# Two buffers for an expert block's result, and its store moved behind the gathers of the next block

### What does this kernel compute?

```python
def hier_moe(x, norm_w, w_group, w_expert, w_gate, w_up, w_down):
    h = rmsnorm(x, norm_w).reshape(n_tok, d)
    ...
    # tokens sorted by expert, each expert's list padded to blocks of 128 rows
    xb = h_pad[buf_tok].reshape(n_blocks, MOE_BLOCK, d)

    def expert_block(args):
        xblk, e = args
        return (jax.nn.silu(xblk @ w_gate[e]) * (xblk @ w_up[e])) @ w_down[e]

    yb = lax.map(expert_block, (xb, blk_eid)).reshape(n_rows, d)
    yb = yb * buf_w[:, None]
    out = jnp.zeros((n_tok + 1, d), yb.dtype).at[buf_tok].add(yb)[:n_tok]
```

### Which lines change?

`y` and `target_now` become two buffers each, chosen by the parity of the expert (not of the block), with one semaphore `y_stored` for each and a run-time count of the stores into each. POOL's step g now gathers both halves of block g+1 and then stores `y` number g, where it stored `y` number g-1 between the two gathers. POOL reads the packed block counts ahead of the first gathers. To make room, one of six early tiles of `x` in the last stage moves into a buffer that is free by then.

```diff
-        target_now = m.sb("target_now", [P, 1], I32)
+        target_now = [m.sb(f"target_now{s}", [P, 1], I32) for s in range(2)]
...
-        y = m.sb("y", [P, D])
+        y = [m.sb(f"y{s}", [P, D]) for s in range(2)]
...
+        y_stored = [m.plain(f"y_stored{s}") for s in range(2)]
...
+        def expert_blocks(eng, each, before=None, words=None, stored=None):
+
+            if words is None:
+                words = block_counts(eng)
             first = 0
             for e in range(E):
                 n = (words[e // PACK] // PACK_BASE ** (e % PACK)) % PACK_BASE
...
                 first = nc.snap(first + n)
+                if stored:
+                    stored.add(e, n)
...
+        class Stored:
+            def __init__(self):
+                self.by = [1, 1]
+
+            def before(self, e, b):
+                return self.by[e % 2] + b
+
+            def add(self, e, n):
+                self.by[e % 2] = nc.snap(self.by[e % 2] + n)
...
-            def name_targets(i):
-                if not (isinstance(i, int) and i == -2):
-                    pool.wait_ge(y_stored, nth_stored(i - 1))
+            def name_targets(i, s, before=None):
+
+                if before is not None:
+                    pool.wait_ge(y_stored[s], nth_dma(before - 1))
                 pool.wait_ge(listed, nth(i - 2))
...
             def each(e, b, g, n):
...
                 name_rows(0, column, g + 1)
                 gather(0, g + 1)
-                name_targets(g - 1)
-                store_y(g - 1)
                 name_rows(1, column, g + 1)
                 gather(1, g + 1)
                 keep_list(column, g + 1)
-
+                name_targets(g, e % 2, stored.before(e, b))
+                store_y(g, e % 2)
+
+            stored = Stored()
+            words = block_counts(pool)
             pool.wait_ge(sources_set, 1)
...
-            name_targets(-2)
-            store_y(-2)
+            for s in range(2):
+                name_targets(s - 2, s)
+                store_y(s - 2, s)
...
-            def take_y(i):
+            def take_y(i, s, before):
                 act.wait_ge(y_ps_done, nth(i))
-                act.wait_ge(y_stored, nth_stored(i - 1))
+                act.wait_ge(y_stored[s], nth_dma(before - 1))
                 act.wait_ge(listed, nth(i - 2))
...
             def each(e, b, g, n):
                 take_aT(g)
-                take_y(g)
+                take_y(g, e % 2, stored.before(e, b))
                 take_rows(g + 1, 0)
```

More of the change, by code:

```diff
@@ L1248, in experts, with block_counts @@
         aT_ps_done, aT_hi_done, aT_lo_done = m.sem("aT_ps_done"), m.sem("aT_hi_done"), m.sem("aT_lo_done")
-        y_ps_done, y_done, y_stored = m.sem("y_ps_done"), m.sem("y_done"), m.plain("y_stored")
+        y_ps_done, y_done = m.sem("y_ps_done"), m.sem("y_done")
+        y_stored = [m.plain(f"y_stored{s}") for s in range(2)]
         all_stored = m.plain("all_stored")
         block = m.block()
[L1253 to L1260, removed]
+        def block_counts(eng):
+            return [eng.value_load(k.blocks[0:1, w:w + 1], min_val=0, max_val=PACK_BASE ** PACK - 1)
+                    for w in range(E // PACK)]
+        def expert_blocks(eng, each, before=None, words=None, stored=None):
+            if words is None:
+                words = block_counts(eng)
             first = 0
@@ L1309, in _ @@
             pool.memset(by_block[:, 0:LAG, 1], 0)
-            pool.memset(y[:], 0.0)
+            for s in range(2):
+                pool.memset(y[s][:], 0.0)
             pool.memset(rows[:], 0.0)
@@ L1335, in keep_list, with store_y @@
                 pool.tensor_copy(by_block[:, bass.ds(g + LAG, 1)], lists[:, bass.ds(column, 1)]).then_inc(listed, 1)
-            def name_targets(i):
-                if not (isinstance(i, int) and i == -2):
-                    pool.wait_ge(y_stored, nth_stored(i - 1))
+            def name_targets(i, s, before=None):
+                if before is not None:
+                    pool.wait_ge(y_stored[s], nth_dma(before - 1))
                 pool.wait_ge(listed, nth(i - 2))
                 stand(pool)
-                pool.tensor_copy(target_now[:].unsqueeze(1), by_block[:, bass.ds(i + (LAG - 2), 1), 0:1])\
+                pool.tensor_copy(target_now[s][:].unsqueeze(1), by_block[:, bass.ds(i + (LAG - 2), 1), 0:1])\
                     .then_inc(target_set, 1)
-            def store_y(i):
+            def store_y(i, s):
                 pool.wait_ge(target_set, nth(i + 2))
@@ L1348, in store_y @@
                 stand(pool)
-                pool.indirect_dma_start(y_rows, bass.IndirectOffsetOnAxis(target_now[:].bitcast(U32), 0),
-                                        y[:], None, bounds_check=2 * T - 1, oob_is_err=False).then_inc(y_stored, DMA)
+                pool.indirect_dma_start(y_rows, bass.IndirectOffsetOnAxis(target_now[s][:].bitcast(U32), 0),
+                                        y[s][:], None, bounds_check=2 * T - 1, oob_is_err=False)\
+                    .then_inc(y_stored[s], DMA)
             def each(e, b, g, n):
@@ L1368, in _ @@
             keep_list(0, 0)
-            name_targets(-2)
-            store_y(-2)
+            for s in range(2):
+                name_targets(s - 2, s)
+                store_y(s - 2, s)
             pool.wait_ge(sources_set, 2)
[L1372 to L1375, removed]
+            blocks = expert_blocks(pool, each, words=words, stored=stored)
+            for i in range(2):
+                name_targets(blocks + i, i, stored.by[i])
+                store_y(blocks + i, i)
             for b in range(2):
                 pool.wait_ge(rows_in[b], nth_dma(blocks))
-            pool.wait_ge(y_stored, nth_stored(blocks + 1))
+            for s in range(2):
+                pool.wait_ge(y_stored[s], nth_dma(stored.by[s]))
             stand(pool)
@@ L1392, in take_aT @@
                     .then_inc(aT_hi_done, 1)
-            def take_y(i):
+            def take_y(i, s, before):
                 act.wait_ge(y_ps_done, nth(i))
-                act.wait_ge(y_stored, nth_stored(i - 1))
+                act.wait_ge(y_stored[s], nth_dma(before - 1))
                 act.wait_ge(listed, nth(i - 2))
                 stand(act)
-                nc.scalar.activation(y[:].rearrange("p (b c) -> p b c", b=2), ps[:, Y:Y + 2], ACT.Copy,
+                nc.scalar.activation(y[s][:].rearrange("p (b c) -> p b c", b=2), ps[:, Y:Y + 2], ACT.Copy,
                                      scale=by_block[:, bass.ds(i + (LAG - 2), 1), 1].bitcast(F32))\
@@ L1436, in each @@
                 take_rows(g + 1, 1)
-            blocks = expert_blocks(act, each, before)
+            stored = Stored()
+            blocks = expert_blocks(act, each, before, stored=stored)
             take_aT(blocks)
-            for i in (blocks, blocks + 1):
-                take_y(i)
+            for i in range(2):
+                take_y(blocks + i, i, stored.by[i])
         @block.vector
@@ L1632, in __init__ @@
         m = Memory(nc, ctx, "finish_early")
-        self.x = m.sb("x", [P, self.TILES, D])
+        own = m.sb("x", [P, self.TILES - 1, D])
+        self.x = [own[:, t] for t in range(self.TILES - 1)] + [carry.src0[:].rearrange("p k t -> p (k t)")]
         self.gain = m.sb("gain", [P, D])
@@ L1648, in load @@
         for t in range(self.TILES):
-            sp.dma_start(self.x[:, t], x_dram[t * P:(t + 1) * P, :]).then_inc(self.x_in[t], DMA)
+            sp.dma_start(self.x[t], x_dram[t * P:(t + 1) * P, :]).then_inc(self.x_in[t], DMA)
 def lru(nc, k, x_dram, y_rows, early, carry, out_early, w_out, w_in, conv_w, conv_b, w_r, b_r, w_i, b_i, lam, yT_dram):
@@ L2094, in finish @@
         x_late = m.sb("x_late", [P, NT - XD, D])
-        x = [early.x[:, t] if t < XD else x_late[:, t - XD] for t in range(NT)]
+        x = [early.x[t] if t < XD else x_late[:, t - XD] for t in range(NT)]
         y_late = m.sb("y_late", [P, YD - YE, 2, D])
```

### Where does the old version spend its time?

One profiled execution on the slowest core, in us unless ns is written; L12 is line 12 of the kernel. 1 busy time (PEld: TensorE's weight loads), 2 busy tenths in 40 slices (PEclk: granted clock), 3 DMA queues, 4 the chain that ended last, 5 costly groups with the idle time before them and its releaser, 6 DMA issues. The chain is left out here.

```text
span 2942.3 us, 41984 instructions
## 1 busy us (share of the span) xinstructions
PE 2619.7 (89%) x12246; PEld 2102.5 (71%) x12246; DVE 1797.8 (61%) x3161; ACT 1667.7 (57%) x2286; POOL 607.7 (21%) x797
## 2 busy tenths in 40 slices
PE   6999999999799589999995999999699599999970
PEld 4878878788688467777773888888588477777750
DVE  4655645455455557466554788887466577555647
ACT  5656656555344356466553777777444376555643
POOL 0000000000011245455450000000011255545530
PEclk9999999999899799999996999999899799999995
DMA  3322322242344469678767455542344488757859
GB/s 111 105 94 80 115 92 81 87 150 66 117 145 156 161 206 313 228 239 290 258 223 250 143 187 171 193 167 84 125 157 150 161 301 307 264 197 256 271 220 383
DMA packets 388258, 536.90 MB, mean 182 GB/s; under 512 B 42352, under 2 KB 312944, under 8 KB 384000
## 3 DMA queue, kind: packets, MB, share of 16 engines
q1 hardware_dynamic: 353104, 457.23, 47.0%
q0 software_dynamic: 32688, 69.29, 6.5%
q10 hardware_dynamic: 2304, 8.39, 0.7%
HBM read 449.32 MB, written 122.22 MB: 194 GB/s over the span
## 5 line engine op out<-in xcount | busy, mean ns | idle before, releaser
L1448 DVE TENSOR_TENSOR experts_gu_lo<-carry_raw,experts_gu_hi 128x1024 fp32r<-128x1024 f32 x256 | 296.5, 1220 | 49.4 <-ACT experts_gu_hi L1407 45.2
L1328 POOL DMA_INDIRECT experts_rows<-h_rows,experts_source_now x194 | 269.0, 1386 | 278.1 <-PE experts_ps L1500 129.4
L118 PE MATMUL experts_ps<-experts_gu_hi,experts_hT_hi 128*128 128x512 f32 x760 | 317.0, 417 | 0.7 <-issue 0.7
L119 PE MATMUL experts_ps<-experts_gu_lo,experts_hT_hi 128*128 128x512 f32 x760 | 301.2, 396 | 0.0
L120 PE MATMUL experts_ps<-experts_gu_hi,experts_hT_lo 128*128 128x512 f32 x760 | 300.2, 395 | 0.0
L1459 DVE TENSOR_TENSOR experts_hT_lo<-experts_ps,experts_hT_hi 128x512 fp32r<-128x512 f32 x194 | 133.4, 688 | 245.9 <-ACT experts_hT_hi L1386 243.3
L1407 ACT ACTIVATE experts_gu_hi<-carry_raw 128x1024 fp32r<-128x1024 f32 x256 | 250.3, 1057 | 32.4 <-DMA carry_raw<-in_moe_w_up 21.9
L963 POOL MEMSET route_empty<- 128x512 int32 x2 | 1.1, 549 | 1279.9 <-POOLq L160 1279.9
L118 PE MATMUL route_ps<-route_w_hi,route_src_hi 128*128 128x512 f32 x512 | 208.7, 408 | 32.5 <-DVE route_w_lo L1031 32.5
L1399 ACT ACTIVATE experts_y<-experts_ps,experts_by_block 128x1024 f32<-128x1024 f32 x99 | 110.7, 1119 | 214.4 <-DMA y_rows<-experts_y,experts_target_now 214.3
L1500 PE MATMUL experts_ps<-ident,experts_rows 128*128 128x128 f32 x776 | 122.3, 281 | 96.7 <-DMA experts_rows<-h_rows,experts_source_now 96.5
(11 more groups left out here) (339 smaller groups left out, 6766.6 us busy)
## 6 DMA issues: line engine op xcount, KB each, us to landing
carry_raw<-in_moe_w_gate SPq DMA_DIRECT2D x64, 1024.0 KB
carry_raw<-in_moe_w_up SPq DMA_DIRECT2D x64, 1024.0 KB
ahead_wd_raw<-in_moe_w_down SPq DMA_DIRECT2D x64, 1024.0 KB
gla_w_raw<-in_gla_w_in SPq DMA_DIRECT2D x32, 1024.0 KB, 7.6
ahead_wd_raw<-in_lru_w_in SPq DMA_DIRECT2D x32, 1024.0 KB, 8.3
gla_w_raw<-in_gla_w_in SPq DMA_DIRECT2D x32, 512.0 KB
x_rows<-route_x_new SPq DMA_DIRECT2D x32, 512.0 KB
h_rows<-route_h SPq DMA_DIRECT2D x64, 256.0 KB
```

What stands on the lines that cost most here:

```text
L118: nc.tensor.matmul(out, w_hi, x_hi, start=first, stop=False)
L119: nc.tensor.matmul(out, w_hi, x_lo, start=False, stop=False)
L1328: pool.indirect_dma_start(rows[:, b], None, h_halves[b], bass.IndirectOffsetOnAxis(source_now[b][:].bitcast(U32), 0), bounds_check=T - 1, ...
L1448: nc.vector.tensor_tensor(gu_lo[:, slot(e), of_part(c)], gu_raw[:, slot(e), of_part(c)], gu_hi[:, slot(e), of_part(c)].bitcast(F32), ALU.s ...
```

### How long did it take before?

| | before |
|---|---|
| median of 3 runs | 2938.6 us (2935.84 to 2942.64) |
| profiled execution, its own time | 2944.38 us |
| profiled execution, its span | 2942.3 us |
| granted TensorE clock, mean over the span | 0.95 |
| PE busy | 2619.7 us (89%) |
| DVE busy | 1797.8 us (61%) |
| ACT busy | 1667.7 us (57%) |
| POOL busy | 607.7 us (21%) |
| ACT idle before `take_y` until the store of `y` landed | 214.3 us, 54 times |

### Did it help?

Run time went up by 2.8%.

| | before | after |
|---|---|---|
| median | 2938.27 us (2935.84 to 2942.64) | 3021.85 us (3019.78 to 3022.32) |
| ratio after to before | | 1.0277, 95% interval 1.0265 to 1.0289 |
| span of the profiled execution | 2942.3 us | 3019.7 us |
| granted TensorE clock, mean | 0.95 | 0.938 |
| PE busy | 2619.7 us | 2633.2 us |

What follows compares the result with a forecast made beforehand. The prediction took PE as the bound in the experts, waiting for gathered rows. It set 37 us lost in stalls against 10 us taken back, 27 us slower: 2965 us, range 2897 to 3015.

Steps and rivals of the forecast that it cites:

- this mechanism: POOL, experts: the half 0 gather goes behind a store waiting for ACT's y, at an expert's first block after weight splits.
- The size of one stall: Experts, PE: half 0 arrives 15.1 us after the step's start, needed at 12.6 us; a stall of about 2.5 us.
- The number of stalls: Experts: one stall per expert of two blocks, some 31; 31 x 1.2 is 37 us lost.
- The credit of 10 us for landing sooner outside weight bursts: One-block experts: weight loads often set the pace, and gathers outside their bursts should land sooner; 10 us taken back.
- The 214 us of ACT's waits for the store that PE would hardly feel: ACT, store of y: its 214 us of waits fall, but PE hardly feels them.
- The way to the other side: Experts: store leaves earlier, half 0 lands within 5 us, most of 58 us goes, about 2897 us; chance of faster 0.30.

### Why was the prediction right in direction and wrong in size?

**The main cause.** After the change POOL stores a block's `y` in the same step in which ACT makes it, and the next block's half 0 gather comes after that store on POOL. At an expert's first block ACT makes `y` only after it has split the next weights, so the gather leaves late and PE stands idle for rows. PE's waits for rows grew from 96.5 to 170.7 us, 74.2 of the 77.4 us by which the profiled span grew. With this order alone put into the kernel before (one buffer, counts read where they were) the kernel took 3029.22 us against 2940.97 before, so the order carries the whole loss; with the same order and `y` taken ahead of the splits, the waits for rows after the stage starts fell to 0.7 and 1.5 us, against 60.4 and 55.6 us after the change, and the time to 2984.36 us. The other half of the loss stayed there, as PE then waited 77.7 us for DVE, whose splits came later. The prediction named this mechanism.

**The size of one stall: right.** It put a stall at about 2.5 us from the chain of `y` ready, issue, store, gather and 7.3 us of landing. Measured: 116.0 us in 44 waits outside the stage starts, 2.6 us each, and in the chain that ended last the gather went out 2.27 us behind the store and landed after 7.54 us.

**The number of stalls: wrong, and the largest miss.** It counted one stall for each of some 31 experts with two blocks, at 2.5 us less the 1.3 us that the old order cost, so 37 us, and took one-block experts as paced by their weight loads. The waits come about once in two blocks, whether the two belong to one expert or to two: 44 for 95 blocks, 116.0 us, where before there had been 52.9 us: a loss of 63 us, 26 more than the term. The chain is a loop over two blocks (the `y` of step g lets the gather for block g+2 go), and in one passage of the second layer it closed in 23.3 us where the old chain's stores stood 21.4 us apart (2604.67 and 2626.06). The second layer, with 14 experts of two blocks, had 21 such waits after its start, and in its first twelve experts, eleven of which have one block, they came at every second expert. From the fourth expert on, the half 0 gathers at these waits left 4.5 to 5.1 us after PE had emptied their half, and those between 0.9 to 2.4 us after it: by the kernel's order a wait puts off PE's next step, but not the `y` that the next gather stands behind.

**The credit of 10 us for landing sooner outside weight bursts: wrong.** It expected a gather to land sooner outside the bursts of weight loads. The gathers in the chain landed 7.15 and 7.54 us after issue, against 7.32 us before, and where PE waited for half 0 it began 7.31 and 7.45 us (medians of the two stages) after the issue, and 6.69 us at the least. With the 10 us taken back the prediction had 27 us for these waits, where 63 us were measured.

**The counts read first: left out of the sum.** Putting that reading back took 14.7 us off the changed kernel (3007.13 us). Measured from the stage's start, the first gather had left 4.6 and 3.4 us later in the two layers, and the first step's store 6.5 and 5.0 us later.

**The clock: left out as well.** PE's busy time grew by 13.5 us for the same instructions, as the granted clock fell from 0.99 and 0.98 in the two stages to 0.95 and 0.94. Where PE had waited 3.32 us for rows until 2469.40, the clock stood at 0.50 (1.2 GHz) from 2470 to 2474 us.

**The 214 us of ACT's waits for the store that PE would hardly feel: right.** They fell to 77.0 us, and PE's waits for ACT's `y` from 5.1 to 3.3 us. With the second buffer and late counts the changed kernel is 22 us faster than with one buffer (3007.13 and 3029.22 us); about 18 us of that is the wait of PE in the first step of each stage (12.31 and 12.64 us with one buffer, 3.13 and 3.67 with two).

**The way to the other side** (half 0 landing within 5 us) did not happen: the gather landed after 7.15 and 7.54 us in the chain, as before, and it is late by its issue.

### What carries over to other kernels?

On an engine that issues in order, an instruction that waits for another engine's fresh result holds everything behind it, so look at what that other engine does ahead of the result before moving a store in front of a prefetch. Count a stall by the length of the loop that makes it (here two blocks), not by the work item at which it was first seen. An idle time of 214 us off the path is no gain to be had, and a read moved to the front of a stage delays the first load by most of its length (4.6 and 3.4 us here).

### What did the runs show of the hardware?

An indirect DMA's issue on POOL waits for DVE's subtractions of the weight splits (both inputs in SBUF). In the changed kernel with ACT's splits halved, 63 indirect issues in 1060 to 1564 and 2410 to 2866 us took over 1.6 us, where an undisturbed one takes 1.04 to 1.1 us; 58 of them overlapped the long subtraction of the down weights (128x2048, 2.29 us), and each of these ended 0.91 to 0.92 us after it. The other five began inside one of the four shorter subtractions of the gate and up weights (128x1024, 1.22 us each, one right behind the other), and each ended 0.90 to 0.93 us after the one in which it began, while the next was running. One of the five (start us, us, engine, line, what, idle before):

```profile
1222.85 4.62 DVE L1474 TENSOR_TENSOR experts_gu_lo<-carry_raw,experts_gu_hi 128x1024 fp32r<-128x1024 f32 x4
1223.15 1.83 POOL L1345 DMA_INDIRECT experts_rows<-h_rows,experts_source_now  x1 [0.91 <-POOL experts_source_now L1339]
```

So the issue is let through between two subtractions, and a long one can hold it longer than four short ones. The Trainium skill's page "SBUF — State Buffer", section "SBUF: two separate sides", says that DVE and GpSimd share a port pair under an exclusive lock for the whole instruction, which a DVE instruction with two SBUF inputs takes only against a GpSimd instruction that reads SBUF, and that GpSimd cannot write a DMA's descriptors while DVE holds the pair in a two-port mode. The trace agrees with a hold to the end of the DVE instruction, for the 63 issues above; which port or lock it is, no run here shows.

The granted clock fell after one wait and came back. Two stretches of the changed kernel, one ahead of the wait of 3.32 us and one behind it (from:to, length, PE, PEld, DVE, ACT, POOL busy with counts, granted clock, DMA share, GB/s):

```profile
2464.00:2468.00 4.00, 2.08 (x10) 1.35 (x8) 3.98 (x4) 3.77 (x4) 2.48 (x3) 1.00 0.98 350
2470.00:2474.00 4.00, 4.00 (x12) 3.23 (x11) 0.69 (x1) 0.60 (x1) 1.43 (x3) 0.50 1.09 367
```

PE is busy for all of the second stretch and yet does 12 instructions there; from 2474 to 2478 us the clock was 0.82, and then 1.00. After the wait of 2.95 us until 2651.40 products kept a pitch of 0.23 us, so not every wait does this. A row wait can so cost more than its own length; what decides it is not tested here.
